# Two of four pairs of down tiles per FFN part as seven block products, inner rows split 12 and 10

## The diff under test

Write the tiles `dn` 2p and 2p+1 as pair p. In each FFN part two of the four pairs, given by `SEVENS`, are computed as 2x2 block products: even and odd inner rows, two output tiles, and two halves of 256 tokens. Each such block takes seven products (the Strassen-Winograd form) in place of eight. There are 2 x 2 x (6 + 5) = 44 blocks in all. The parts get 12 and 10 inner rows, so that rows pair up.

The operand differences (`forms`) are made by VectorE with each odd `up` row and split by ScalarE and GpSimd. The weight sums of two blocks (`summed`, six 128x128 sums) are made by VectorE from the loaded unit, made high by ScalarE and low by VectorE (`sums_low`); the four plain or summed blocks that remain go by ScalarE and GpSimd as before. VectorE combines the seven results into X (`seven_results`). Buffers of the ring of three are given back by a new semaphore `used` in the down stage. The product of gate and value now lies in PSUM or in `acc`, and the norms of the second layer use `Bhi` and `Blo`. The diff, cut to its core (`gate` and `val` are the two halves of an `up` tile):

```diff
-FH = DFF // P // 2
+FR = [12, 10]
+F0 = [0, 12]
+FT = DFF // P
+assert sum(FR) == FT
...
+SEVENS = {(0, 0): [1, 3], (0, 1): [1, 2], (1, 0): [1, 3], (1, 1): [1, 2]}
...
+        def seven(l, f, pairs):
+            quads = [(p, q) for p in pairs for q in range(FR[f] // 2)]
+            while len(self.split) % UT:
+                self.split.append(None)
+            at = len(self.split) // UT
+            units = [quads[i:i + 2] for i in range(0, len(quads), 2)]
+            for p in pairs:
+                mine = [i for i, u in enumerate(units) if any(x[0] == p for x in u)]
+                tile(("dn", l, f, 2 * p), [("resid", RAT[f"f{l}{f}"] + 2 * p + 2)])
+                weights = []
+                for i in mine:
+                    if units[i][0][0] == p:
+                        weights += ["summed"] * UT
+                        for a, b in ((0, 0), (1, 1), (0, 1), (1, 0)):
+                            weights += [(f"dn{l}", F0[f] + 2 * x[1] + a, 2 * x[0] + b) for x in units[i]]
+                            weights += [None] * (2 - len(units[i]))
+                tile(("dn", l, f, 2 * p + 1), [("resid", RAT[f"f{l}{f}"] + 2 * p + 2)], weights)
+                for i in mine:
+                    for s in (at + 2 * i, at + 2 * i + 1):
+                        self.last["split", s] = len(self.free) - 1
...
+                pairs = SEVENS[l, f]
+                for p in range(1, 4):
+                    if p in pairs:
+                        if p - 1 not in pairs:
+                            seven(l, f, [x for x in range(p, 4) if all(y in pairs for y in range(p, x + 1))])
+                        continue
+                    before = len(self.free)
+                    for m in (2 * p, 2 * p + 1):
+                        tile(("dn", l, f, m), [("resid", RAT[f"f{l}{f}"] + m + 1)], w(m, range(FR[f])))
+                    self.leaves(before)
+                self.dn_end[l, f] = (len(self.split) - 1) // UT
...
+        Thi, Tlo = ([Thalf[4 * q + 2 * i:4 * q + 2 * i + 2] for q in range(6)] for i in range(2))
+        t_raw = sq_row[:, 1280:2304].rearrange("p (i t) -> p i t", i=4)
+        hf_even = acc[:, 0:T]
+        sums_of = [cv[:, i, :, :].rearrange("p a t -> p (a t)")[:, 0:6 * P] for i in range(2)]
+        held, vsum, qsum, wsum = (hf_flat[:, T + HT * i:T + HT * i + HT] for i in range(4))
...
+            def seven(l, f, i):
+                s_sums, s_blocks, quads = plan.sevens[i]
+                end = FR[f] // 2 - 1
+                for n, (s, forms) in enumerate(((s_sums, 3), (s_blocks, 4))):
+                    lows(s)
+                    for x in range(forms):
+                        for o, (p, q) in enumerate(quads):
+                            if n == x == q == 0:
+                                tile(("dn", l, f, 2 * p))
+                                tile(("dn", l, f, 2 * p + 1))
+                            ya, yb = (PS[plan.slot[plan.index["dn", l, f, 2 * p + h]]] for h in range(2))
+                            if n == x == 0:
+                                pe.wait_ge(sem("tlo"), pair_of(l, f, q) + 1)
+                            form = lambda t: tuple(y[q][t // 2][:, t % 2, :] for y in (Thi, Tlo))
+                            block = lambda a, b: tuple(y[:, 2 * q + a, HT * b:HT * b + HT] for y in (Fhi, Flo))
+                            if n == 0:
+                                at, mov, opens = [(yb[:, T:T + HT], form(T3), True), (ya[:, T + HT:2 * T], form(T1), True),
+                                                  (yb[:, 0:HT], form(T2), True)][x]
+                            else:
+                                at, mov, opens = [(yb[:, HT:T], block(0, 0), False), (ya[:, T:T + HT], form(T4), False),
+                                                  (ya[:, HT:T], block(1, 1), True), (ya[:, 0:HT], block(1, 0), False)][x]
+                            c = slice((2 * x + o) * P, (2 * x + o + 1) * P)
+                            last = product(at, (whi[:, plan.ring[s], c], wlo[:, plan.ring[s], c]), mov, q == 0 and opens, q == end, True)
+                            if n == 1 and x == 3 and q == end:
+                                last.then_inc(sem("psum"), 2)
+                                ended.append(p)
+                    if s in plan.used:
+                        last.then_inc(sem("used"), 1)
...
                         done(last)
-                    for m in range(2, 8 - l * f):
-                        tile(("dn", l, f, m))
-                        done(linear(("dn", l, f, m), Fhi, Flo, 0, SAT[f"act{l}{f}"] + 1, XO))
...
+            def convert_to(end):
+                while converted[0] <= end:
+                    s = converted[0]
+                    was = plan.freed_by[s]
+                    if was in plan.used:
+                        ac.wait_ge(sem("used"), plan.used[was])
+                    else:
+                        ac.wait_ge(sem("psum"), plan.last[("split", was)] + 1)
+                    part, i = plan.part.get(s, (None, None))
+                    if part == "sums":
+                        ac.wait_ge(sem("s2"), i + 1)
+                        dst, src = whi[:, plan.ring[s], 0:6 * P], sums_of[i % 2]
+                    else:
+                        c = plan.unit_at[("split", s)]
+                        ac.wait_ge(sem("s4") if part else sem(f"ld{c % RAW}"), i + 1 if part else 16 * (c // RAW + 1))
+                        dst, src = whi[:, plan.ring[s], :], raw[:, c % RAW, :]
+                    nc.scalar.activation(dst, src, ACT.Copy).then_inc(sem("whi"), 1)
+                    converted[0] += 1
+                    split_at.append(len(plan.free) - 1)
...
+                if end[0] == "dn":
+                    convert_to(plan.sevens[plan.groups[end[1:]][-1]][1])
                 for m in range(8):
                     psum(("evb", m // 2) if end[0] == "ev" and m < 4 else (*end, m))
                     for k in range(m - 1, m + 1) if m == 1 else [m] * (m > 1):
                         ahead(k)
...
+            def forms_high(l, f, q):
+                n = pair_of(l, f, q)
+                ac.wait_ge(sem("tr"), n + 1)
+                for i in range(2):
+                    act(Thi[q][i], t_raw[:, 2 * i:2 * i + 2, :], ACT.Copy, sem_name="thi")
+                forms_at.append((converted[0], q, n))
             def ffn(l):
                 for f in range(2):
-                    for r in range(FH):
+                    for r in range(FR[f]):
                         ps = psum(("up", l, f, r))
                         if f == r == 0:
                             root(f"ffn{l}")
-                        j = (2 * l + f) * FH + r
+                        j = row_of(l, f, r)
                         if j >= 3:
                             ac.wait_ge(sem("hf"), hf_of(j - 3))
                         ac.wait_ge(sem("scaled"), j + 1)
-                        for part in range(2):
-                            c = (part * 2 + f) * FH + r
-                            act(cv[:, j % 3, part, :], ps[:, part * T:(part + 1) * T], ACT.Identity,
-                                v_(f"ffn_b{l}", c), v_(f"ffn_w{l}", 88 + c), "ca")
...
                         ac.wait_ge(sem("conv"), 4 * j + 2)
-                        act(tmp[:, j % 2, 0:T], cv[:, j % 3, 0, :], ACT.Silu, sem_name="se")
-                        high(Fhi[:, r, :])
+                        act(gate, cv[:, j % 3, 0, :], ACT.Silu, sem_name="se")
+                        high(Fhi[:, r, :], val if r % 2 else hf_even)
+                        if r and r % 2 == 0:
+                            forms_high(l, f, r // 2 - 1)
                     if f == 0:
-                        for m in range(8):
-                            psum(("dn", l, f, m))
+                        psum(("dn", l, f, 0))
+                    forms_high(l, f, FR[f] // 2 - 1)
+                    if f == 0:
+                        convert_to(plan.dn_end[l, f])
...
+            convert_to(plan.sevens[plan.groups[1, 1][-1]][1])
...
+                while forms_at and forms_at[0][0] <= s:
+                    _, q, n = forms_at.pop(0)
+                    for i in range(2):
+                        po.wait_ge(sem("thi"), 2 * n + i + 1)
+                        lo = nc.gpsimd.tensor_tensor(Tlo[q][i], t_raw[:, 2 * i:2 * i + 2, :], Thi[q][i].bitcast(fp32), ALU.subtract)
+                    lo.then_inc(sem("tlo"), 1)
...
+                    downs(*end[1:], 3)
                 for m in range(8):
                     if end[0] == "ev" and m < 4:
                         resid(("evb", m // 2), m, at=m % 2 * T)
-                    elif end[0] == "dn" and m < 2:
-                        resid((*end, 1), m, at=m * T)
-                    else:
+                    elif end[0] != "dn" or m >= 6:
                         resid((*end, m), m)
                     for k in range(m - 1, m + 1) if m == 1 else [m] * (m > 1):
                         ahead(k)
                 nsq[0] += 8
+            def summed(i):
```

(196 more changed lines are left out.)

56 lines of the change are left out of this document (32 added, 24 removed).

## What the kernel has to compute

```python
def causal_dwconv(x, w, b):
    k_w = w.shape[0]
    s = x.shape[1]
    xp = jnp.pad(x, ((0, 0), (k_w - 1, 0), (0, 0)))
    return b + sum(w[k] * xp[:, k:k + s] for k in range(k_w))
...
def conv_ffn(x, w_up, w_conv, b_conv, w_down):
    h = causal_dwconv(x @ w_up, w_conv, b_conv)
    gate, val = jnp.split(h, 2, axis=-1)
    return (jax.nn.silu(gate) * val) @ w_down
...
    for layer in range(DEPTH):
        y = rmsnorm(h, mix_norm_g[layer])
        ...                                  # layer 0: S5 and gated MLP; layer 1: short convolution
        h = h + mix
        h = h + conv_ffn(rmsnorm(h, ffn_norm_g[layer]), ffn_w_up[layer], ffn_conv_w[layer],
                         ffn_conv_b[layer], ffn_w_down[layer])
    return rmsnorm(h, final_norm_g)
```

## Where the time went without the edit

| what | value |
|---|---|
| time, median of 3 runs (lowest to highest) | 1990.55 us (1989.06 to 1993.39) |
| the profiled execution's own time | 1985.93 us |
| its span | 1984.2 us |
| TensorE matmuls busy | 1893.5 us (95%), 11647 instructions |
| TensorE weight loads | 1564.6 us (79%) |
| VectorE busy | 1064.2 us (54%) |
| ScalarE busy | 895.2 us (45%) |
| GpSimd busy | 725.6 us (37%) |
| share of TensorE in the chain that ended last | 83% |

### Profiler output for the unedited kernel

How to read it: one execution, slowest core, us unless ns; L and a number is a source line. 1 busy time by engine, 2 the same in 40 slices (tenths; PEclk the granted TensorE clock), 3 DMA queues, 4 the chain that set the end, 5 groups by cost and what they waited for, 6 DMA issues and landing times.

```text
span 1984.2 us, 29514 instructions
## 1 busy us (share of the span) xinstructions
PE 1893.5 (95%) x11647; PEld 1564.6 (79%) x11647; DVE 1064.2 (54%) x1511; ACT 895.2 (45%) x1239; POOL 725.6 (37%) x527
## 2 busy tenths in 40 slices
PE   5999999998989999989899999999999999999997
PEld 4887888886877888768657888888888788888886
DVE  5123777775267656868985551354434555513543
ACT  4344777776246445462334442344333344423432
POOL 1323222224211112143514454454545544544543
PEclk8999999999999999999999999999999999999999
DMA  8221113114111111131212333232333223232331
GB/s 308 67 69 40 65 55 107 55 54 160 54 51 61 47 55 54 54 107 65 74 34 94 97 95 96 96 96 96 95 96 96 95 81 101 95 97 96 96 96 54
DMA packets 48825, 168.72 MB, mean 85 GB/s; under 512 B 5552, under 2 KB 7856, under 8 KB 48688
## 3 DMA queue, kind: packets, MB, share of 16 engines
q1 hardware_dynamic: 46384, 162.03, 25.1%
q10 hardware_dynamic: 2304, 4.81, 0.7%
HBM read 164.72 MB, written 2.10 MB: 84 GB/s over the span
## 4 chain that ended last, share of the span: by engine, by line
PE 83%; DVE 10%; ACT 4%; issue 1%; DMA 1%; POOL 0%; ACTq 0%; SPq 0%; DVEq 0%
PE ps L576 25%; PE ps L577 24%; PE ps L578 24%; PE ps L707 3%; PE ps L726 2%; ACT sq L1113 2%; DVE X L1644 1%; DMA raw<-in_units 1%; PE ps L610 1%; DVE wS L2166 1%; DVE wS L1638 1%; DVE hf L1818 1%; PE ps L893 1%; DVE hf L1638 1%; DVE sp L1638 1%
## 5 line engine op out<-in xcount | busy, mean ns | idle before, releaser
L1621 POOL TENSOR_TENSOR wlo<-raw,whi 128x512 fp32r<-128x512 f32 x482 | 651.7, 1380 | 1022.9 <-ACT whi L1095 1022.9
L1095 ACT ACTIVATE whi<-raw 128x1024 fp32r<-128x1024 f32 x251 | 258.5, 1056 | 500.7 <-PE ps L578 486.4
L576 PE MATMUL ps<-Ahi,whi 128*128 128x512 f32 (+1 forms) x784 | 308.3, 393 | 13.7 <-POOL wlo L1621 6.4
L577 PE MATMUL ps<-Alo,whi 128*128 128x512 f32 (+1 forms) x784 | 304.8, 389 | 0.0
L578 PE MATMUL ps<-Ahi,wlo 128*128 128x512 f32 (+1 forms) x784 | 303.3, 387 | 0.0
L576 PEld LDWEIGHTS ps<-Ahi,whi 128*128 128x128 f32 x784 | 148.1, 189 | 49.6 <-issue 8.5
L1638 DVE TENSOR_TENSOR ps<-ps,rstd 128x1024 f32<-128x1024 f32 (+1 forms) x60 | 69.7, 1162 | 208.3 <-PE ps L578 176.0
L578 PEld LDWEIGHTS ps<-Ahi,wlo 128*128 128x128 f32 x784 | 148.2, 189 | 31.1
L577 PEld LDWEIGHTS ps<-Alo,whi 128*128 128x128 f32 x784 | 148.3, 189 | 29.9 <-issue 0.5
L1644 DVE SCALAR_TENSOR_TENSOR cv<-ps,vec,cv 128x511 f32<-128x511 f32 (+1 forms) x176 | 131.9, 749 | 70.6 <-ACT cv L1113 66.0
L576 PE MATMUL ps<-Fhi,whi 128*128 128x512 f32 (+1 forms) x427 | 166.0, 389 | 3.4 <-DVE Flo L1638 3.4
(11 more groups left out here) (296 smaller groups left out, 3858.1 us busy)
## 6 DMA issues: line engine op xcount, KB each, us to landing
raw<-in_units SPq DMA_DIRECT2D x299, 512.0 KB, 3.5
X<-in_xT SPq DMA_DIRECT2D x4, 512.0 KB, 9.4
X<-in_xT ACTq DMA_DIRECT2D x4, 512.0 KB, 5.2
out_xT<-X SPq DMA_DIRECT2D x8, 256.0 KB, 2.3
CX<-in_ctxT SPq DMA_DIRECT2D x4, 256.0 KB, 9.7
acc<-in_rope ACTq DMA_DIRECT2D x1, 384.0 KB, 3.2
gmw<-in_gmw ACTq DMA_DIRECT2D x1, 384.0 KB, 4.2
bs<-in_bs ACTq DMA_DIRECT2D x1, 384.0 KB, 4.7
```

The costliest lines, as they stand in the source:

```text
L576: nc.tensor.matmul(out, sh, mh, start=first, stop=False)
L577: nc.tensor.matmul(out, sh, ml, start=False, stop=False)
L1095: nc.scalar.activation(whi[:, s % CONV, :], raw[:, c % RAW, :], ACT.Copy).then_inc(sem("whi"), 1)
L1621: lo = nc.gpsimd.tensor_tensor(wlo[:, s % CONV, cols], raw[:, plan.unit_at[("split", s)] % RAW, cols], whi[:, s % CONV, cols].bitcast(fp32 ...
```

## Forecast, written ahead of the run

TensorE was taken to set the pace, so only its own work or new waits count: -12 (products) + 8 (mixer) + 2 (final norm) + 6 (groups) = +4 us, giving 1995 us, range 1985 to 2007.

## Timing with the edit

Change in run time: +4.2%.

The kernel takes 2073.74 us after the change (median of 4 runs, 2069.52 to 2080.52) against 1989.8 us before: a ratio of 1.0423, 95% interval 1.0391 to 1.0455. It is slower by 84 us. The profiled execution has a span of 2072.4 us against 1984.2, 88.2 us more.

A forecast was written before the change was run, and what follows sets the result against it.

The forecast's parts named there:

- the saving of the products: On TensorE in the down tiles: a block falls from 2.75 us to 2.47, about 12 us less over 44 blocks.
- The weight loads: On TensorE in the down tiles: they hide behind the 256-column matmuls too, at a pitch of 0.118 us.
- the direction: Whole kernel: slower by 4 us; chances given were slower 0.5, within 0.2% 0.3, faster 0.2.
- VectorE's program order: On VectorE: it has room on average but runs added work in order, making TensorE wait at mixer, final norm and groups.
- late feed rows at the second layer's mixer: Ahead of the second layer's mixer: VectorE needs 27 us, TensorE wants the last row after 18.5, so 8 us new wait.
- the final norm: At the final norm: pressed the same way as the mixer, about 2 us of new wait.
- waits inside the groups: Inside the groups: sums, high and low parts through three buffers, and combining between pairs, may cost 6 us, an estimate.
- a row's low part and square sum: VectorE's rows ahead of the second layer's mixer: low part 1.2 us, square's sum 1.7, estimated less with GpSimd resting; about 2.5 a row.

## Review

### Why the prediction was wrong

The forecast was 1995 us, slower by about 4; measured were 2073.74, slower by 84.

**The main cause is that weight units (sets of eight weight blocks) were ready late at three kinds of place, by where the units begin and by the order in which they were prepared.** TensorE waited 77.8 us in 32 pieces for the low part of a weight unit, where the kernel before had no such wait from 1000 us on. With three edits to the units' alignment and to that order alone, the same products and nearly the same work on the other engines, the kernel took 1999.95 us, 73.8 less.

Below, an ordinary pair is a pair of down tiles that is still summed block by block, a group is a run of pairs in the new form, and the feed is the row-by-row preparation of the next norm.

**What held: the saving of the products.** Seven products over 256 columns in place of four blocks over 512 were to save 0.27 us a block, 12 us over 44 blocks. Two blocks took 4.95 us in the trace after, against 5.50: 0.273 a block, which over 44 blocks is 12 us. The weight loads, 0.19 us each, hid behind 256 columns as well: from start to start of two matmuls it took 0.118 us.

**What held: the direction, and that VectorE's program order costs time.** The forecast named late feed rows at the second layer's mixer (8 us), the final norm (2) and waits inside the groups (6, an estimate). The direction owes something to luck: the sum was only 4 us from nothing, and of its 16 us of waits the 10 at the mixer and the norm did not show in the changed kernel.

**The step that failed** is that in-group estimate of 6 us, taken as the whole of what the weight ring would cost. It looked for late weights only within the groups. There the trace shows 23.7 us of waits (for low parts made by VectorE). Another 54.1 us (for low parts made by GpSimd) stand at the borders of the groups and far behind them, which the forecast put at nothing. The third point below lies inside the groups, the first two outside:

- *Half a unit off.* In the first layer's second part, which has ten inner rows, an ordinary pair has 20 weight blocks, two and a half units of eight. Behind a padded group this shifts all weights by half a unit until the next group pads again: through the mixer and a whole up stage. An up tile of 16 blocks then needs parts of three units, and a unit that is shared by two tiles is given back when the second tile ends, not when its own last block has been used. All engines' timeline in that up stage (start, duration; in brackets the idle time before and what ended it):

```profile
1684.63 2.01 ACT L1243 ACTIVATE whi<-raw 128x1024 fp32r<-128x1024 f32 x2 [5.11 <-PE ps L678]
...
1685.77 5.03 POOL L1811 TENSOR_TENSOR wlo<-raw,whi 128x512 fp32r<-128x512 f32 x4 [7.39 <-ACT whi L1243]
...
1688.44 0.47 PE L676 MATMUL ps<-Bhi,whi 128*128 128x512 f32 x1 [1.18 <-POOL wlo L1811]
```

  ScalarE was idle 5.11 us until a tile ended, GpSimd 7.39 until ScalarE had converted, and TensorE then stood 1.18 us. Such a wait stands once per tile, 18 times between 1490 and 1800 us. Filling up that one pair to whole units took 20.4 us off. The Trainium skill, Perfetto Trace Analysis, section "Optimization Strategy", says that the same gap repeating on the engine that should be saturated can mean that there is not memory enough for the next tile, by the number of buffers or the tile sizes. Here the ring of three buffers was large enough for this stage once the units lay on tile borders: TensorE was then busy for 25.00 us of a window of 25 in the same up stage.

- *Conversions behind the feed.* The weights of the last ordinary pair could be converted only after ScalarE had squared rows for the next norm, and those waited for VectorE, which was still combining. ScalarE's timeline of the changed kernel:

```profile
1436.38 0.63 ACT L1282 ACTIVATE sq<-X 128x512 f32<-128x512 f32 x1 [13.20 <-DVE acc L1828]
1437.04 0.72 ACT L1282 ACTIVATE Bhi<-X,vec 128x512 fp32r<-128x512 f32 x1
1437.79 0.63 ACT L1282 ACTIVATE sq<-X 128x512 f32<-128x512 f32 x1
1438.46 2.95 ACT L1243 ACTIVATE whi<-raw 128x1024 fp32r<-128x1024 f32 x3
```

  ScalarE was idle 13.20 us with three units to convert behind it; TensorE waited 14.1 us there and 11.0 at the same place in the second layer. Between the two parts of a layer it waited twice 3.9 us, because the next up tile's first units were converted only when the group's last tile had ended. With the conversions of both kinds put ahead, and nothing else, the kernel took 35.2 us less.

- *A look-ahead that reached too far.* In the first groups VectorE turned to the sums of a unit that lies behind an ordinary pair, whose load could not start yet. VectorE's timeline of the changed kernel:

```profile
1215.36 0.96 DVE L1828 TENSOR_TENSOR wlo<-cv,whi 128x768 fp32r<-128x768 f32 x1
1222.17 1.44 DVE L1828 TENSOR_TENSOR cv<-raw 128x512 f32<-128x512 f32 x1 [5.85 <-DMA raw<-in_units]
...
1226.44 0.96 DVE L1828 TENSOR_TENSOR wlo<-cv,whi 128x768 fp32r<-128x768 f32 x1
```

  The low sums at 1226.44, which TensorE wanted at 1222, stood behind that wait of 5.85 us for a load that had been issued only at 1218.76. Without this reach the kernel took 19.1 us less.

**Sizes that were off.** The mixer's feed was hidden behind the 14.1 us wait in the changed kernel. With the conversions put ahead it showed, as a single wait of 2.8 us, not 8: a row's low part and square sum took 1.5 us together, not 2.5, while GpSimd was idle for 9.2 us beside them (with GpSimd at work one such sum took 1.67 us in place of 0.69). With the same edit the final norm lost 0.8 us more than before, not 2. Inside the groups, 11.4 us of waits for low sums stayed when the three causes were gone, about twice the 6 that were estimated for it.

**The sum.** The span grew by 88.2 us in the profile. Of that 77.8 are new waits; the 12 us saved go off, and about 22 are left. The forecast had no term for the lower clock behind long waits. There TensorE's matmuls start at about twice their usual distance (0.427 us in place of 0.229 at 512 columns, 0.213 in place of 0.118 at 256), which adds about 15 us by the trace, 14 more than before. The remaining 8 us or so stay open.

### What to carry to other kernels

A cheaper product is worth its saving only if its operands come at the old time: follow each new buffer from its release to the matmul at the borders of the changed stage, not only inside it. Padding or odd tile sizes in a ring that is released by tile can shift every later stage, so compare the alignment of units and tiles behind the change as well. When an engine works in program order, as VectorE and ScalarE do here, whatever another engine waits for belongs ahead of look-ahead work whose own input is not there yet.

### What the runs showed of the hardware

The granted clock fell behind the longer waits of TensorE, and the next matmuls paid for it. TensorE's timeline of the changed kernel, after a wait of 3.09 us that ended at 2002.51 (start, duration):

```profile
2003.32 0.28 PE L676 MATMUL ps<-T,whi 128*128 128x256 f32 x1
2003.44 0.28 PE L677 MATMUL ps<-T,whi 128*128 128x256 f32 x1
...
2005.17 0.41 PE L677 MATMUL ps<-T,whi 128*128 128x256 f32 x1
2005.39 0.41 PE L678 MATMUL ps<-T,wlo 128*128 128x256 f32 x1
```

The distance goes from 0.12 to 0.22 us, at a granted clock of 0.50, although TensorE was at work again. The Trainium skill, TensorE: Matmul & The Clock Gate, section "What's actually happening", says that the gate knows a full and a half rate only, 2.4 and 1.2 GHz. The two distances come near that ratio.

Some of VectorE's operations with two operands in SBUF were about twice as long, or more, when GpSimd worked at the same time. In the feed of the kernel with the earlier conversions the same operation on a row, and GpSimd's work beside the second one, read (start, duration):

```profile
1436.26 0.75 DVE L1834 SCALAR_TENSOR_TENSOR Blo<-X,vec,Bhi 128x512 fp32r<-128x512 f32 x1 [0.86 <-ACT Bhi L1282]
...
1437.99 2.49 POOL L1811 TENSOR_TENSOR wlo<-raw,whi 128x512 fp32r<-128x512 f32 x2 [2.16 <-ACT whi L1243]
...
1439.32 1.71 DVE L1834 SCALAR_TENSOR_TENSOR Blo<-X,vec,Bhi 128x512 fp32r<-128x512 f32 x1 [0.86 <-ACT Bhi L1282]
```

In that trace, from 1195 us on, the six such operations that met no work of GpSimd all took 0.75 us, the ten that met some 0.75 to 1.71. This fits that the feed, during which GpSimd had mostly nothing to do, ran faster than the rows of before had suggested.
